# Reordering the first loads, transposes and matmul halves of a streamed two-layer mixer kernel

## The diff under test

The loads change order: the first half of PREV's rows is loaded before unit 0, the first half of OWN's rows is issued by ScalarE, and the second halves of both come behind unit 1. Both tiles' first halves are transposed before unit 0. Unit 0's matmuls run half by half: two of its four contraction blocks for OWN (high, low) and PREV (high, low), then the other two. Its split is cut into quarters, of which GpSimd casts two, and unit 1's cast is cut into two halves. The transposes of the second halves move in STEPS from behind GB0 and GA0 to behind GA0 and Q0. The throwaway matmuls ahead of the first unit, 8 and 9 before, become 4, 1 and 14.

```diff
@@ -41,11 +41,12 @@
 HIS = 4
 AHEAD = 3
 
-WARM = (8, 9)
+WARM = (4, 1, 14)
 
 PARTS = 2
 PK = UK // PARTS
 PW = UW // PARTS
+QW = UW // UK
 BANKS = 3
 
 
@@ -113,7 +114,7 @@
     before = [("h", t, 0) for t in ((PREV,) if layer else (OWN, PREV))]
 
     after = {
-        (FIRST_PANELS[layer][0], 0): [("h", OWN, 1)], (FIRST_PANELS[layer][1], 0): [("h", PREV, 1)],
+        (FIRST_PANELS[layer][0 if layer else 1], 0): [("h", OWN, 1)], (FIRST_PANELS[layer][1 if layer else 2], 0): [("h", PREV, 1)],
         ("GA", 0) if layer else ("Q", 1): [("taps", RE), ("taps", IM)], ("VS", 0): [("wave", RE), ("wave", IM)],
         ("P", 1): [("k",)], ("ZC", 0): [("q", OWN)], ("U", 0): [] if layer else [("sgu", t) for t in both],
         ("U", 1): [("sgu", OWN)] if layer else [("q", PREV)],
@@ -310,7 +311,7 @@
         raw_loaded = [sem(f"raw_loaded{i}") for i in range(RAWS + len(SPARE))]
         x_loaded = [[sem(f"x_loaded{t}{half}") for half in range(2)] for t in range(2)]
         part_loaded = [sem(f"part_loaded{i}") for i in range(PARTS)]
-        first_hi, first_lo = sem("first_hi"), sem("first_lo")
+        first_hi, pool_hi, half_hi, first_lo = sem("first_hi"), sem("pool_hi"), sem("half_hi"), sem("first_lo")
         ident_loaded, norm_loaded, rows_loaded, cols_loaded = sem("ident_loaded"), sem("norm_loaded"), sem("rows_loaded"), sem("cols_loaded")
         rope_loaded, sgu_loaded, mask_loaded = sem("rope_loaded"), sem("sgu_loaded"), sem("mask_loaded")
         band_loaded, mixw_loaded = sem("band_loaded"), sem("mixw_loaded")
@@ -344,6 +345,14 @@
         S = slice(CHUNK, P)
         B0, B1, B2, B3 = (slice(b * BLOCK, (b + 1) * BLOCK) for b in range(4))
 
+        def first_made(part, k):
+
+            if part == LO:
+                return (lo_made, 1) if k == UK - 1 else (first_lo, k + 1)
+            if k % PK:
+                return pool_hi, k // PK + 1
+            return (hi_made, 1) if k == UK - PK else (first_hi, 1)
+
         def ahead_of(u):
 
             return u + 1 + min(AHEAD + (u + AHEAD + 1 >= FIFTH), u + 1)
@@ -455,11 +464,11 @@
 
             sp.dma_start(ident[:], ident_in).then_inc(ident_loaded, 16)
             sp.dma_start(norm_g[:], norm_cols).then_inc(norm_loaded, 16)
-            load_rows(OWN, 0)
+            load_rows(PREV, 0)
             for i in range(PARTS):
                 at = slice(i * PW, (i + 1) * PW)
                 sp.dma_start(raws[0][:, at], wstream[0][:, at]).then_inc(part_loaded[i], 16)
-            load_rows(PREV, 0)
+            load_unit(1)
             for t in (OWN, PREV):
                 load_rows(t, 1)
 
@@ -471,7 +480,7 @@
                 16: ((from_f, from_waves, from_f_loaded),),
                 UNITS_OF[1, "Q"][0]: ((conv_w[0:BLOCK], conv_taps[1], conv_w_loaded),),
             }
-            for u in range(1, UNITS):
+            for u in range(2, UNITS):
                 load_unit(u)
                 if u == UNITS_OF[1, "Q"][0]:
 
@@ -505,13 +514,20 @@
                     if i == 0 and uses_before(L, name, t):
 
                         pe.wait_ge(panel_sem(L, name, t), uses_before(L, name, t))
-                if u:
+                if u == 1:
+                    pe.wait_ge(half_hi, 1)
+                elif u:
                     pe.wait_ge(hi_made, u + 1)
                 weights = [w.rearrange("p (k n) -> p k n", k=steps) for w in (wlos[slot_of(u)][:], his[HI_SLOTS[u][1]][:])]
 
 
-                passes = [(part, ts) for ts in ([(t,) for t in tiles] if u == 0 else [tiles]) for part in (HI, LO)]
-                for part, ts in passes:
+                whole = range(steps)
+                if u == 0:
+
+                    passes = [(part, (t,), whole[i * PK:(i + 1) * PK]) for i in range(PARTS) for t in tiles for part in (HI, LO)]
+                else:
+                    passes = [(part, tiles, whole) for part in (HI, LO)]
+                for part, ts, ks in passes:
                     if part == LO:
                         if (name, i) == AMID and L + 1 < LAYERS:
                             job(L + 1, ("h", OWN, 0))
@@ -525,14 +541,11 @@
                             source = branch_t[BRANCHES.index(name[1]) % 2][t]
                         else:
                             source = fold_t if beside else act_t[t]
-                        for k in range(steps):
-                            if u == 0 and t == OWN and k == 0:
-                                pe.wait_ge(first_hi if part == HI else first_lo, 1)
-                            elif u == 0 and t == OWN and k == PK:
-                                if part == HI:
-
-                                    job(L, ("h", PREV, 0))
-                                pe.wait_ge(hi_made if part == HI else lo_made, 1)
+                        for k in ks:
+                            if u == 0 and t == OWN:
+                                pe.wait_ge(*first_made(part, k))
+                            elif u == 1 and part == HI and t == OWN and k == PK:
+                                pe.wait_ge(hi_made, u + 1)
                             kk = i * steps + k
                             if beside:
                                 sides = (source[:, kk, :, :].rearrange("p s q -> p (s q)"),)
@@ -683,11 +696,11 @@
                     if L == 0 and key in (("Q", 0), ("Q", 1)):
 
                         pe.wait_ge(halo_folded, key[1] + 1)
-                    if L == 0 and key == ("h", PREV, 0):
-
-                        warm_up(WARM[1])
-                    elif kind == "job":
+                    if kind == "job":
                         job(L, key)
+                        if L == 0 and key[0] == "h" and key[2] == 0:
+
+                            warm_up(WARM[1 + key[1]])
                     elif kind == "unit":
                         unit(L, *key)
 
@@ -700,9 +713,9 @@
                 for u in range(split[0], min(upto, UNITS)):
                     if u == 0:
                         for i in range(PARTS):
-                            at = slice(i * PW, (i + 1) * PW)
+                            at = slice(i * PW, i * PW + QW)
                             act.wait_ge(part_loaded[i], 16)
-                            nc.scalar.copy(his[0][:, at], raws[0][:, at]).then_inc(hi_made if i == PARTS - 1 else first_hi, 1)
+                            nc.scalar.copy(his[0][:, at], raws[0][:, at]).then_inc(first_made(HI, i * PK)[0], 1)
                         split[0] = 1
                         continue
 
@@ -711,6 +724,12 @@
                     if done:
 
                         act.wait_ge(unit_done, done)
+                    if u == 1:
+
+                        nc.scalar.copy(his[slot][:, 0:PW], raws[slot_of(u)][:, 0:PW]).then_inc(half_hi, 1)
+                        nc.scalar.copy(his[slot][:, PW:], raws[slot_of(u)][:, PW:]).then_inc(hi_made, 1)
+                        split[0] = u + 1
+                        continue
                     nc.scalar.copy(his[slot][:], raws[slot_of(u)][:]).then_inc(hi_made, 1)
                     split[0] = u + 1
 
@@ -909,18 +928,19 @@
                 nc.scalar.copy(edge[B3, :], glu[B3, PREV, :])
                 nc.scalar.copy(edge[0:CHUNK, :], glu[S, PREV, :]).then_inc(edge_hi, 1)
 
+            act.dma_start(xs[:, OWN, 0:W], x_own[:, 0:W]).then_inc(x_loaded[OWN][0], 16)
             act.wait_ge(norm_loaded, 16)
 
             nc.scalar.activation(vstd[:, 0:1], norm_g[:, 0, 0:1], ACT.Copy)
             for L in range(LAYERS):
                 for kind, key in STEPS[L]:
                     if kind == "job":
-                        if L == 0 and key == ("h", PREV, 0):
-
-                            split_hi(1)
                         if L == 0 and key == ("sgu", OWN):
                             act.wait_ge(cols_loaded, 16)
                         job(L, key)
+                        if L == 0 and key == ("h", PREV, 0):
+
+                            split_hi(1)
                         continue
                     if kind == "amid":
 
@@ -1002,11 +1022,10 @@
 
                 for u in range(split[0], min(upto, UNITS)):
                     if u == 0:
-                        for i in range(PARTS):
-                            at = slice(i * PW, (i + 1) * PW)
-                            dve.wait_ge(hi_made if i == PARTS - 1 else first_hi, 1)
-                            tt(wlos[0][:, at], raws[0][:, at], his[0][:, at].bitcast(F32), ALU.subtract
-                               ).then_inc(lo_made if i == PARTS - 1 else first_lo, 1)
+                        for k in range(UK):
+                            at = slice(k * QW, (k + 1) * QW)
+                            dve.wait_ge(*first_made(HI, k))
+                            tt(wlos[0][:, at], raws[0][:, at], his[0][:, at].bitcast(F32), ALU.subtract).then_inc(first_made(LO, k)[0], 1)
                         split[0] = 1
                         continue
                     dve.wait_ge(hi_made, u + 1)
@@ -1310,13 +1329,13 @@
             for L in range(LAYERS):
                 for kind, key in STEPS[L]:
```

(10 more changed lines are left out.)

## The computation

```python
def hybrid_layer(x, cos, sin, norm_g, w_in, ...):
    h = rms_norm(x, norm_g)
    proj = h @ w_in
    (q, k, v, z_a, p_in, z_b, u, v_sgu, z_c, glu_a, glu_b, z_d,
     merge) = jnp.split(proj, SPLIT_POINTS, axis=-1)
    q = apply_rope(rms_norm(q.reshape(B, S, N_Q_HEADS, HEAD_DIM), q_norm_g), cos, sin)
    k = apply_rope(rms_norm(k.reshape(B, S, N_KV_HEADS, HEAD_DIM), k_norm_g), cos, sin)
    o_a = window_attention(q, k, v, attn_sinks)
    o_b = multiscale_pool(p_in, pool_mix, pool_scale)
    o_c = spatial_gating(u, v_sgu, sgu_ln_g, sgu_ln_b, sgu_w, sgu_b)
    o_d = conformer_conv(glu_a, glu_b, conv_w, conv_b, conv_ln_g, conv_ln_b)
    branches = jnp.stack([o_a * jax.nn.silu(z_a), o_b * jax.nn.silu(z_b),
                          o_c * jax.nn.silu(z_c), o_d * jax.nn.silu(z_d)], axis=2)
    branch_out = jnp.einsum('bsnw,nwd->bsnd', branches, w_branch)
    gates = jax.nn.sigmoid(merge.reshape(B, S, N_BRANCHES, D))
    return x + jnp.sum(gates * branch_out, axis=2) @ w_out
```

## Baseline

| | |
|---|---|
| measured time, median of 3 runs | 442.8 us (442.77 to 442.88) |
| profiled execution's own time | 442.75 us |
| span of its slowest core | 441.0 us |
| TensorE busy | 429.4 us (97%) |
| VectorE busy | 359.4 us (82%) |
| ScalarE busy | 310.2 us (70%) |
| granted TensorE clock | 1.0 on all cores (0.999 on one) |

### Its profile

The page is one execution under the profiler, slowest core; times in us unless marked ns, Lnnn a source line. Parts: engine busy times, 40 slices in busy tenths (PEclk is TensorE's granted clock), DMA queues, the critical chain, the costliest instruction groups (busy, mean ns, idle before and its releaser), DMA issues. The chain is left out here.

```text
span 441.0 us, 5461 instructions; the slowest of 8 cores (439.0 to 441.0 us)
## 1 busy us (share of the span) xinstructions
PE 429.4 (97%) x2040; PEld 350.2 (79%) x2040; DVE 359.4 (82%) x347; ACT 310.2 (70%) x351; POOL 70.2 (16%) x61
## 2 busy tenths in 40 slices
PE   5899999999999999999999999999999999999997
PEld 5688978888888777788888887888878887788775
DVE  1486599858896747679998788968999999989996
ACT  3588943885596757387666566997789897879840
POOL 2001300000000310507489300000000000114400
PEclk9999999999999999999999999999999999999999
DMA  6999985876455645469986566686689999999901
GB/s 183 316 340 318 331 287 192 271 242 233 182 183 188 244 163 190 150 228 279 323 293 232 202 232 234 199 279 233 244 273 317 348 343 341 316 326 332 351 10 48
DMA packets 16970, 110.18 MB, mean 250 GB/s; under 512 B 2160, under 2 KB 2544, under 8 KB 4272
## 3 DMA queue, kind: packets, MB, share of 16 engines
q1 hardware_dynamic: 16800, 108.46, 72.3%
q10 hardware_dynamic: 144, 1.38, 1.3%
HBM read 109.30 MB, written 0.52 MB: 249 GB/s over the span
## 5 line engine op out<-in xcount | busy, mean ns | idle before, releaser
L997 DVE TENSOR_TENSOR wlo<-raw,whi 128x2048 fp32r<-128x2048 f32 (+1 forms) x99 | 229.9, 2347 | 15.2 <-ACT whi L714 11.9
L714 ACT CAST whi<-raw 128x2048 fp32r<-128x2048 f32 x97 | 184.6, 1922 | 16.5 <-PE psum L543 11.0
L543 PE MATMUL psum<-whi,act_t 128*128 128x512 f32 (+1 forms) x752 | 184.4, 389 | 4.1 <-ACT whi L705 1.8
L543 PEld LDWEIGHTS psum<-whi,act_t 128*128 128x128 f32 x752 | 135.3, 188 | 33.0 <-issue 4.5
L543 PE MATMUL psum<-wlo,act_t 128*128 128x512 f32 (+1 forms) x376 | 96.7, 384 | 1.2 <-DVE wlo L997 1.2
L543 PEld LDWEIGHTS psum<-wlo,act_t 128*128 128x128 f32 x376 | 68.8, 188 | 15.9 <-DVE wlo L997 2.2
L1371 POOL TENSOR_TENSOR mixed<-mixed,prod 128x512 f32<-128x512 f32 x8 | 20.4, 2546 | 158.1 <-DVE prod L997 157.5
L543 PE MATMUL psum<-wlo,fold_t 128*128 128x512 f32 (+1 forms) x160 | 41.8, 384 | 0.0
L543 PE MATMUL psum<-whi,fold_t 128*128 128x512 f32 (+1 forms) x160 | 41.8, 384 | 0.0
L543 PE MATMUL psum<-whi,branch_t 128*128 128x512 f32 x160 | 40.8, 401 | 0.0
L735 ACT COPY fold_lo<-psum 64x512 f32<-64x512 f32 x28 | 16.1, 576 | 30.7 <-PE psum L543 30.6
(11 more groups left out here) (158 smaller groups left out, 346.3 us busy)
## 6 DMA issues: line engine op xcount, KB each, us to landing
raw<-wstream SPq DMA_DIRECT2D x97, 1024.0 KB, 6.9
rowb<-rows SPq DMA_DIRECT2D x1, 1344.0 KB, 15.7
rowb<-rows ACTq DMA_DIRECT2D x1, 1344.0 KB, 9.6
raw<-wstream SPq DMA_DIRECT2D x2, 512.0 KB, 7.4
band<-bands SPq DMA_DIRECT2D x1, 640.0 KB, 9.4
xs<-x_own SPq DMA_DIRECT2D x2, 256.0 KB, 6.1
xs<-x_prev SPq DMA_DIRECT2D x2, 256.0 KB, 8.4
sguw<-sgu_wt SPq DMA_DIRECT2D x1, 512.0 KB, 14.2
```

Source lines behind the costliest of these rows:

```text
L543: mm = nc.tensor.matmul(panel_bank(L, name, t)[:, 0:width], side, weights[part][:, k, :], start=part == HI and kk == 0 and n == 0, stop=pa ...
L714: nc.scalar.copy(his[slot][:], raws[slot_of(u)][:]).then_inc(hi_made, 1)
L997: return nc.vector.tensor_tensor(out_, a, b, op)
```

## Expected

TensorE was taken to bound the kernel behind the start. The front's 2 us are swallowed by unit 3's wait, net 4.4 us later: 442.8 + 4.4 = 447.2 us; predicted 447.4 us, range 445.3 to 450.0, widened upwards for the clock.

## On the chip

Run time went up by 1.7%.

The changed kernel takes 450.4 us (median; 449.86 to 450.63) against 442.8 us for the kernel before (442.73 to 442.88). The ratio is 1.017 with a 95% interval of 1.0158 to 1.0182: slower by 7.6 us. The profiled execution took 449.86 us, and the slowest core's span is 448.0 us.

The account below looks back on a forecast made before the run.

Parts of the forecast that it names:

- The bound: Behind the start TensorE bounds the kernel, busy for all of 100 to 200 us; early waits reach the end almost whole.
- The wait itself: Before unit 3's second half: PREV's low part ready at about 36.1 us against 31.7 before, 4.4 us later.
- The step that failed: the clock: Behind unit 3's stand of about 5 us TensorE's clock may fall for a while; unpriced, it widens the range upwards.
- the sum without it: Whole kernel without a lower clock: 442.8 + 4.4 = 447.2 us.
- The front: First units: waits removed, unit 1 landing about 1.7 us sooner, TensorE about 2 us ahead at unit 2, then swallowed.
- The strongest way to the other side: At unit 3: PREV's low part comes in time, the front's 2 us stay, about 440.8 us; chance of faster 0.10.

## Review

### Why the prediction was right about the wait and wrong in its size

**The main cause.** In the changed kernel TensorE stands in the middle of unit 3 for the second half of the PREV tile's rows. ScalarE and VectorE come to these rows only after they have split units 4 and 5, because the change put the rows' job behind the third unit in the common order. On top, the stand lowers TensorE's clock to half for 3.4 us on four cores and 6.8 us on the other four, the slowest core among these. Four changed kernels show it. With only the two splits moved behind the rows and all else as changed, the kernel took 442.56 us instead of 450.37. With the new places of the second halves alone, put into the old kernel, it took 450.69 us. With these places undone and the rest of the change kept, it took 442.22 us, where the kernel before took 442.81. With everything as changed and 18 throwaway matmuls put into the stand, which kept the clock up, it took 447.72 us. Only the third of these times is a median, of ten runs between 441.61 and 442.96 us; the other three are one run each, so a difference from them is good to about 0.7 us.

**The bound: right.** The forecast said that TensorE bounds the kernel behind the start and that a wait added there reaches the end almost whole. It is busy for all of the stretch from 100 to 200 us in both traces, before the change and after. With the stand filled and the clock kept up, the wait cost 447.72 - 442.81 = 4.9 us at the end. On the core that is slowest in each trace, the second half of unit 3 began 4.0 us later (35.73 us against the 31.7 that the forecast had worked out for the kernel before).

**The wait itself: right, and a little too small.** The forecast chained unit 5's landing, its cast, its subtraction and PREV's low part to "ready at about 36.1 us". On the slowest core the matmuls began at 35.73 us, and over the eight cores between 33.94 and 36.27. The forecast's 4.4 us against the 4.9 measured is 0.5 us short, which is no more than single runs differ by. If it is real, this can be its source: the forecast counted on the slowest core of the kernel before, which came to unit 2 at 25.18 us, while the other cores came there between 23.15 and 25.04 us and so had more to lose. That was not tried. The forecast also left out that TensorE would stand 1.48 us for the second half of the OWN tile's rows. It had that tile's eight matmuls done by about 31 us, and they were done at 31.49 (29.41 + 2.08), long before PREV's rows were ready, so this cost nothing. The chain is a matter of program order, and the trace of the run with the splits moved back shows it: VectorE begins the rows' low part at 28.95 us instead of 34.56. That fits the Trainium skill, "TensorE: Matmul & The Clock Gate", Part 1, architectural detail, which says that ScalarE and VectorE take their instructions in strict order of arrival.

**The step that failed: the clock.** The forecast named a lower clock behind the stand as possible, put it at no price and let it widen only the top of the range; the forecast time, 447.4 us, stood 0.2 us above the sum without it. It was the larger part of the miss. On the slowest core the granted clock was 1.00 until 35 us, in the stand, 0.54 in the microsecond in which the stand ended, 0.50 from 36 to 41 us, 0.55 in the next microsecond and 1.00 from 42 us on. Eight matmuls took 3.78 us where they take 2.1 at the full clock. With the stand filled by throwaway matmuls, and the rows ready no sooner, the clock stayed up and the kernel took 447.72 us, so the low clock is worth 450.37 - 447.72 = 2.7 us. The two terms, 4.9 us and 2.7 us, add up to the measured 7.6 us because both are counted from the same run, so the sum proves nothing by itself. The timelines do: from PREV's first matmul to the next unit the slowest core of the changed kernel took 6.6 us, and the slowest with the stand filled took 3.8, which is 2.8 us more at the low clock. Over the cores this loss lay between 1.3 and 2.8 us, and the time of the kernel goes by the slowest core. The Trainium skill, "TensorE: Matmul & The Clock Gate", Part 1, What's actually happening, says that TensorE's clock is gated to 1.2 GHz when it idles and goes back to 2.4 GHz with activity, with no level of this gate between. The same page, HAM oscillation, counts half of the time at the low level as the price. The trace agrees nearly: on the slowest core TensorE worked at the low clock from 35.73 to about 41.9 us, and half of these 6.2 us is 3.1 us by that rule, an estimate, where the timelines give 2.8 and the two runs differ by 2.7.

**The front: right in direction, too large in size.** The forecast had TensorE about 2 us ahead at unit 2. Over the cores' medians it was 24.15 us before and 22.84 after, 1.3 us, and it still owed PREV's transposes (0.35 us until the matmuls behind them begin), so about 1 us. Left alone, with the second halves at their old places, the front gave 0.6 us of the total. Unit 1 did land earlier (14.05 us instead of 17.30), more than was forecast. But unit 0 began at 11.30 us on the slowest core of the changed kernel, against 10.35 on that of the old one, and the cores' medians are 11.49 and 9.84. From there up to unit 2 the timelines show no wait of TensorE on any core, so what was won behind the begin of unit 0 was in part lost ahead of it. TensorE's throwaway matmuls ahead of it ran right up to it (8.26 + 3.29 = 11.5, the end of a matmul in flight being modelled), though ScalarE had made the first quarter of its weights by 10.36 (9.69 + 0.67); that their number holds unit 0 is read from these rows and was not tried:

```profile
8.26 3.29 PE L688 MATMUL psum<-ident 128*128 128x128 f32 x28
...
9.69 0.67 ACT L718 CAST whi<-raw 128x512 fp32r<-128x512 f32 x1
...
11.30 1.17 PE L556 MATMUL psum<-whi,act_t 128*128 128x512 f32 x4
...
22.69 2.09 PE L556 MATMUL psum<-whi,act_t 128*128 128x512 f32 x8
```

The same two places, the begin of unit 0 and of unit 2, on the slowest core of the kernel before:

```profile
10.35 1.16 PE L543 MATMUL psum<-whi,act_t 128*128 128x512 f32 x4 [1.76 <-ACT whi L705]
...
25.18 2.09 PE L543 MATMUL psum<-whi,act_t 128*128 128x512 f32 x8
```

In the change as made this gain is swallowed by the stand, as forecast.

The strongest way to the other side, that the rows are ready in time and the front's 2 us stay, did not come about. The runs show what it would have been worth. With the late places kept and the rows ready in time, because the two splits came behind them, the kernel took 442.56 us, 0.25 less than before, which is within the differences of single runs. With the places undone it was 0.6 us less.

### What to carry to other kernels

When a job is moved one place down a common order, look at what every engine does between the old place and the new: here the matmul engine lost nothing by the later transposes, but the two engines behind it had work ahead of time (splits of later units) in the gap, and the job that a matmul needed at once stood behind it. Price a stand of TensorE of several microseconds twice, once for the wait and once for the slower clock behind it. If the wait can't be removed, throwaway matmuls in it bought back 2.7 of 7.6 us here. Take the size of a wait from all cores: the slowest one may be late already and hides part of it.

### What the runs showed of the hardware that was not expected

The clock fell on all eight cores at stands of 3.6 to 5.7 us (the changed kernel's mean clock lies between 0.992 and 0.996 on each in the profiled execution). It was at half for 3.4 us on four cores and for 6.8 us on the other four, and not by the length of the stand: the shortest, 3.61 us, is among those with 6.8. It fell on some cores inside the stand and on others up to 0.8 us behind it. So the low clock behind such a stand cost between 1.3 and 2.8 us. Stands of up to 1.8 us, in the kernel before and in the one with the splits moved back, left it at 1.00. But they are not safe. In the kernel with the old front and the new places of the second halves, core 0 stood 1.77 us for PREV's rows early in unit 0, and its clock was at half behind it for 3.4 us:

```profile
12.02 0.84 PE L551 MATMUL psum<-ident,xs 128*128 128x128 f32 x4 [1.77 <-DMA xs<-x_prev]
```

```profile
13.00:14.00 1.00, 1.00 (x4) 0.71 (x3) 0.04 (x1) 1.00 (x4) 0.00 (x0) 0.50 1.12 397
```

TensorE's first matmuls waited for the identity matrix: until 4.7 us on the slowest core of the changed kernel, until 2.7 before. The same 64 KB were issued at the same time, 0.75 us, but in the changed kernel ScalarE's load of 256 KB was issued beside them at 0.76 us. Over all cores the wait was 2.5 to 2.7 us in the kernel before and in the one that has the old loads and the new places of the second halves, and 3.0 to 4.7 us in the four kernels with the new loads. A second queue opened early seems to delay the small load that everything waits for; which of the two reordered row loads does it was not taken apart. The waits of the kernel before:

```profile
PE psum L675 <- DMA ident<-ident_in: 2.7, 1, 2.7
PE psum L543 <- ACT whi L705: 1.8, 1, 1.8
...
PE psum L543 <- DVE act_t L1022: 0.9, 2, 0.5
```
